# Rounded high and low parts for the u half of the gMLP projection, its first output rows, the attention output projection and half of the last queries

**Trace summary.** One profiled execution on the slowest core, in us unless ns is written; L12 is line 12 of the kernel. 1 busy time (PEld: TensorE's weight loads), 2 busy tenths in 40 slices (PEclk: granted clock), 3 DMA queues, 4 the chain that ended last, 5 costly groups with the idle time before them and its releaser, 6 DMA issues.

```text
span 1082.4 us, 11639 instructions; the slowest of 8 cores (1050.3 to 1082.4 us)
## 1 busy us (share of the span) xinstructions
PE 886.0 (82%) x2913; PEld 453.6 (42%) x2913; DVE 557.0 (51%) x1359; ACT 387.5 (36%) x1066; POOL 314.8 (29%) x293
## 2 busy tenths in 40 slices
PE   7999999886868686777677667778889899887997
PEld 6899754443424242423232112335334375432222
DVE  3513226545555555555555566645654432378784
ACT  4531012434343434343333344234434313234453
POOL 1100002423333323333323343323323100134672
PEclk8889999899989898999998998899989999999999
DMA  8997745999999999999999999999999878155400
GB/s 251 332 332 236 223 166 169 320 339 335 340 339 337 336 331 345 339 336 340 336 338 334 341 338 335 332 332 343 343 326 339 317 247 264 42 200 214 186 2 9
DMA packets 50146, 304.76 MB, mean 282 GB/s; under 512 B 11560, under 2 KB 11648, under 8 KB 14616
## 3 DMA queue, kind: packets, MB, share of 16 engines
q0 software_dynamic: 39984, 242.07, 65.4%
q1 hardware_dynamic: 10096, 61.94, 17.5%
HBM read 343.62 MB, written 2.62 MB: 320 GB/s over the span
## 4 chain that ended last, share of the span: by engine, by line
DMA 45%; PE 36%; DVE 7%; issue 6%; ACT 3%; POOL 1%; ACTq 0%; DVEq 0%; SPq 0%; POOLq 0%
DMA ring<-in_uv,expert 43%; PE ps L688 12%; PE ps L573 5%; PE ps L586 4%; DVE ring L1462 4%; PE ps L932 3%; DMA late<-in_uv,expert 2%; PE ps L541 2%; PE ps L543 2%; PE ps L542 2%; POOL ring L498 1%; PE ps L745 1%; PE ps L606 1%; ACT diag L1095 1%; PE ps L847 1%
## 5 line engine op out<-in xcount | busy, mean ns | idle before, releaser
L688 PE MATMUL ps<-ring,diag 128*128 128x512 f32 (+2 forms) x992 | 498.1, 643 | 157.5 <-ACT diag L1095 157.1
L498 POOL DMA_INDIRECT ring<-in_uv,expert x248 | 282.8, 1140 | 578.4 <-PE ps L688 439.6
L1462 DVE SCALAR_TENSOR_TENSOR ring<-ring,hrow 128x1024 f32<-128x1024 f32 x200 | 245.0, 1226 | 285.1 <-DMA ring<-in_uv,expert 282.4
L688 PEld LDWEIGHTS ps<-ring,diag 128*128 128x128 f32 (+2 forms) x992 | 161.5, 175 | 463.7 <-issue 462.9
L1087 ACT ACTIVATE coef<-coef,stat 128x1 f32<-128x1 f32 x208 | 61.2, 294 | 362.7 <-DVE ring L1462 340.4
L1089 ACT ACTIVATE coef<-coef,gate 128x1 f32<-128x1 f32 x264 | 77.7, 294 | 24.9 <-ACT coef L1087 0.7
L1462 DVE SCALAR_TENSOR_TENSOR ring<-ring,xr 128x1024 f32<-128x1024 f32 x48 | 57.4, 1223 | 12.7 <-DMA ring<-in_uv,expert 11.5
L586 PE MATMUL ps<-ring,uT 128*128 128x512 f32 (+1 forms) x128 | 59.2, 616 | 0.0
L1095 ACT ACTIVATE diag<-ident,coef 128x128 f32<-128x128 f32 x128 | 51.4, 402 | 19.0 <-ACT coef L1089 0.9
L1095 ACT ACTIVATE diag<-twin,coef 128x80 f32<-128x80 f32 (+1 forms) x136 | 48.0, 353 | 20.9 <-ACT coef L1089 0.9
L573 PE MATMUL ps<-xT,ring 128*128 128x208 f32 x256 | 50.5, 358 | 0.0
(11 more groups left out here) (263 smaller groups left out, 804.0 us busy)
## 6 DMA issues: line engine op xcount, KB each, us to landing
late<-in_peer_q SPq DMA_DIRECT2D x13, 1024.0 KB, 12.6
ring<-in_w_in_v SPq DMA_DIRECT2D x8, 1024.0 KB, 22.1
ring<-in_w_in_u SPq DMA_DIRECT2D x8, 1024.0 KB, 28.6
ring<-in_w_out SPq DMA_DIRECT2D x8, 1024.0 KB, 7.7
ring<-in_uv,expert POOLq DMA_INDIRECT x248, 18.8
ring<-in_peer_q SPq DMA_DIRECT2D x3, 1024.0 KB, 7.2
late<-in_w_k SPq DMA_DIRECT2D x3, 1024.0 KB, 11.3
late<-in_w_v SPq DMA_DIRECT2D x3, 1024.0 KB, 11.1
```

Source lines behind the costliest of these rows:

```text
L498: pool.indirect_dma_start(places(slot(n)), None, i[f"uv{layer}"], bass.IndirectOffsetOnAxis(expert[:, u, k:k + 1], 0), bounds_check=last_e ...
L688: last = pe.matmul(ps[0:outs, bank + half, :], diag[:, n % DIAGS, 0:outs], places(slot(n))[:, at:at + 512], start=(u == units[0] and k == ...
L1462: dve.scalar_tensor_tensor(out=places(slot(n))[:, 0:D], in0=places(slot(n))[:, 0:D], scalar=1.0, in1=h, op0=ALU.mult, op1=ALU.mult, accum_ ...
```

**Starting point.**

| | before |
|---|---|
| time, median of 3 runs | 1087.08 us (1086.73 to 1088.81) |
| the profiled execution's own time | 1083.95 us |
| its span, slowest of 8 cores | 1082.4 us (cores 1050.3 to 1082.4) |
| busy: PE, PEld, DVE, ACT, POOL | 886.0, 453.6, 557.0, 387.5, 314.8 us |
| chain that ended last, by engine | DMA 45%, PE 36%, DVE 7%, issue 6%, ACT 3% |
| granted TensorE clock, first three of 40 slices | 0.8, 0.8, 0.8 of full speed |

**Task.**

```python
def mixer_a(h, w_in, v_norm, w_s, b_s, w_out):
    z = jax.nn.gelu(h @ w_in)
    u, v = jnp.split(z, 2, axis=-1)
    v = rmsnorm(v, v_norm)
    ...
    gate = chunk_spatial_mix(v.reshape(B, L, A_GROUPS, A_GROUP_DIM), w_s, b_s).reshape(B, L, D_AV)
    out = (u * gate) @ w_out
    ...

def mixer_b(h, kv, w_q, w_o, slopes, attend):
    ...
    return merged.reshape(B, L, ATT_W) @ w_o

def peer_block(h, w_q, sub_keys, u_tab, v_tab):
    T = h.shape[0]
    q = (h @ w_q).reshape(T, PEER_HEADS, 2, D_HALF)
    ...
    a = jnp.einsum('td,thkd->thk', h, u_tab[expert]).astype(jnp.float32)
    coef = (g * jax.nn.gelu(a)).astype(h.dtype)
    return jnp.einsum('thk,thkd->td', coef, v_tab[expert])
```

**Modification.** u's projection now uses fp32r parts: hv_hi and hv_lo (the normed input) lie a fixed stride apart, so that one product with the high weights moves 2 x 208 columns (low part and high part side by side), and a second one with the low weights adds 208 columns onto the high part's half. ScalarE copies one half out of PSUM, VectorE adds the other, and GELU follows one chunk later. The first tile's output rows, the attention's output projection and the first two of four query pairs of the second layer become three fp32r products each. ScalarE makes the high parts, VectorE the low ones; for five of the sixteen chunks of the output rows GpSimd makes them. GpSimd also applies the masks to the gate's weights, which VectorE did. The gates run eight chunks behind u instead of six. One exponent on ScalarE moves behind the third query pair instead of the second, and one weight block waits for the first output rows instead of u. The second tile's output rows stay plain float32.

```diff
-LAG = 6
+GPSIMD_PARTS = (3, 6, 9, 12, 15)
+LAG = 8
...
+            pool.tensor_tensor(wsX[:], wsX[:], maskX[:].unsqueeze(1).broadcast_to((P, AG, P)), ALU.mult)
...
+            for k in GPSIMD_PARTS:
+                n, half = FIRST_BLOCK["w_out"] + k // 2, slice(k % 2 * D, (k % 2 + 1) * D)
+                pool.wait_ge(wout_high, k + 1)
+                pool.tensor_tensor(wout_lo[n % 2][:, half], places(PLACE_OF[n])[:, half], w_hi[:, n % 2, half], ALU.subtract).then_inc(wout_rest, 1)
...
-                out = ps[:, U_BANKS[f % 4], 0:T0]
+                out = ps[:, U_BANKS[f % 4], 0:2 * T0]
                 for c in range(DC):
...
-                    last = pe.matmul(out, places(r)[:, at:at + P], hvT[:, c, 0:T0],
-                                     start=(c == 0), stop=(c == DC - 1))
+                    pe.matmul(out, w_hi[:, n % 2, at:at + P], hv_both[:, :, c * TV:c * TV + T0], start=(c == 0), stop=False)
+                    last = pe.matmul(out[:, T0:2 * T0], w_lo[:, PLACE_OF[n], at:at + P], hv_hi[:, c, 0:T0], start=False, stop=(c == DC - 1))
...
+            def first_output_rows(f):
...
+                for cs in (slice(0, 512), slice(512, D)):
+                    out = ps[:, cs.start // 512, :]
+                    high, low = w_hi[:, n % 2, half][:, cs], wout_lo[n % 2][:, half][:, cs]
+                    pe.matmul(out, uT_hi[:, f, :], high, start=(f == 0), stop=False)
+                    pe.matmul(out, uT_hi[:, f, :], low, start=False, stop=False)
+                    last = pe.matmul(out, uT_lo[:, f, B0:T0], high, start=False, stop=(f == FC - 1))
+                last.then_inc(outx_full, 1)
...
-                    last = pe.matmul(ps[0:T1, n, :], oT[:, gc, :], places(r)[:, at:at + 512],
-                                     start=False, stop=(gc == AC - 1))
+                    pe.matmul(ps[0:T1, n, :], oT_hi[:, gc, :], wo_hi[:, gc // 2, cols], start=False, stop=False)
+                    last = pe.matmul(ps[0:T1, n, :], oT_hi[:, gc, :], low(PLACE_OF[FIRST_BLOCK["w_o"] + gc // 2])[:, cols],
+                                     start=False, stop=False)
...
+            for n in range(2):
+                for gc in range(AC):
+                    cols = slice(gc % 2 * D + n * 512, gc % 2 * D + (n + 1) * 512)
+                    last = pe.matmul(ps[0:T1, n, :], oT_lo[:, gc, :], wo_hi[:, gc // 2, cols], start=False, stop=(gc == AC - 1))
+                last.then_inc(x2_full, 1)
...
+                    if h < 2:
...
+                        for c in range(DC):
+                            pe.matmul(ps[0:T1, 4 + half, 0:256], hT1_hi[:, c, :], high[:, c], start=(c == 0), stop=False)
+                            pe.matmul(ps[0:T1, 4 + half, 0:256], hT1_hi[:, c, :], rest[:, c], start=False, stop=False)
+                        pe.wait_ge(hT1_made, 3)
+                        for c in range(DC):
+                            last = pe.matmul(ps[0:T1, 4 + half, 0:256], hT1_lo[:, c, :], high[:, c], start=False, stop=(c == DC - 1))
...
                 act.wait_ge(u_full, f + 1)
-                act.activation(uT[:, f, :], ps[:, U_BANKS[f % 4], 0:T0], ACT.Gelu_apprx_tanh).then_inc(u_moved, 1)
+                act.activation(uT[:, f, :], ps[:, U_BANKS[f % 4], 0:T0], ACT.Copy).then_inc(u_halved, 1)
+                if f:
+                    gelu_of_u(f - 1)
+                if f % 2 and f < 12:
+                    high_weights(V_BLOCKS + 2 + f // 2)
...
+            def sum_u(f):
+
+                dve.wait_ge(u_halved, f + 1)
+                dve.tensor_tensor(uT[:, f, :], uT[:, f, :], ps[:, U_BANKS[f % 4], T0:2 * T0], ALU.add).then_inc(u_summed, 1)
...
+            def split_u(f):
+
+                dve.wait_ge(u_high, f + 1)
+                dve.tensor_tensor(uT_lo[:, f, B0:T0], uT[:, f, B0:T0], uT_hi[:, f, :], ALU.subtract).then_inc(u_split, 1)
...
+            low_outputs(0)
             for nth in range(2):
...
+            low_outputs(1)
...
+            low_outputs(2)
+            for n in range(3):
+                low_queries1(n)
             own = slice(0, T1)
-            dve.wait_ge(x2_full, AC // 2)
+            dve.wait_ge(x2_full, 1)
             dve.tensor_copy(xq[:, 0:512], ps[own, 0, :]).then_inc(x2_moved, 1)
```

More of the change, by code:

```diff
@@ L225, in build @@
         assert end <= cursor["at"]
+        uT_at = end - 4 * FC * T0
         (S2, pT, dist, sel), end = share(places_at, ("S2", [P, 2, NG, T0]), ("pT", [P, 2, 2, NG * P]), ("dist", [P, NG, T0]),
@@ L234, in build, with low @@
         Ss = at_address("Ss", places_at + 4 * BLK * SS_PLACE, [NSR, SCOLS])
+        late_lo = at_address("late_lo", mixer_at, [P, PLACES - MIXER, BLK], F32R)
+        def low(r):
+            return w_lo[:, r, :] if r < MIXER else late_lo[:, r - MIXER, :]
+        wo_hi = at_address("wo_hi", places_at + 4 * BLK * 2, [P, 3, BLK], F32R)
+        q1_hi = [at_address(f"q1_hi{n}", places_at + 4 * BLK * r, [P, BLK], F32R) for n, r in enumerate((5, 6, 7, 0))]
+        (hT1_hi, hT1_lo), _ = share(places_at + 4 * BLK * 2, ("hT1_hi", [P, DC, T1]), ("hT1_lo", [P, DC, T1]), dt=F32R)
+        wout_lo = [at_address(f"wout_lo{n}", at, [P, BLK], F32R) for n, at in enumerate((mixer_at, cursor["at"] + 4 * 2 * D))]
+        uT_lo = at_address("uT_lo", uT_at, [P, FC, T0], F32R)
         xr_at = cursor["at"]
@@ L245, in build @@
         hvT = xT
+        HV_PARTS = (xr_at + 4 * 2 * D - mixer_at) // (4 * DC * TV)
+        hv_both = at_address("hv_both", mixer_at, [P, HV_PARTS + 1, DC * TV], F32R)[:, 0:HV_PARTS + 1:HV_PARTS, :]
+        hv_lo, hv_hi = (hv_both[:, part, :].rearrange("p (c t) -> p c t", c=DC) for part in range(2))
         w_hi = at_address("w_hi", cursor["at"], [P, 2, BLK], F32R)
+        uT_hi = at_address("uT_hi", cursor["at"] + 4 * 2 * BLK, [P, FC, P], F32R)
         w_lo = at_address("w_lo", places_at, [P, MIXER, BLK], F32R)
         (xq,), _ = share(cursor["at"], ("xq", [T1, D]))
+        oT_lo = at_address("oT_lo", cursor["at"] + 4 * D, [P, AC, T1], F32R)
         hT = place("hT", [P, DC, T0])
@@ L258, in build @@
         q0T = place("q0T", [P, HP, P])
-        oT, Qd = at_address("oT", cursor["at"] + 448, [P, AC, T1]), at_address("Qd", cursor["at"] + 2112, [P, AC, NSR])
+        oT_hi, Qd = at_address("oT_hi", cursor["at"] + 448, [P, AC, T1], F32R), at_address("Qd", cursor["at"] + 2112, [P, AC, NSR])
         qAT, qBT = place("qAT", [P, 2, PH, A]), place("qBT", [P, 2, PH, B0 - A])
         assert end <= cursor["at"]
-        (gmix,), end = share(cursor["at"], ("gmix", [P, 2, T0]))
         kT = place("kT", [P, AC, T0])
-        assert end <= cursor["at"]
-        (ws1, maskX, mask1), end = share(cursor["at"], ("ws1", [P, AG, N1]), ("maskX", [P, P]), ("mask1", [P, N1]))
+        (ws1, maskX, mask1, gmix), end = share(cursor["at"], ("ws1", [P, AG, N1]), ("maskX", [P, P]), ("mask1", [P, N1]), ("gmix", [P, 2, T0]))
         vrow = place("vrow", [P, 2, AW])
@@ L312, in build @@
         ones_set = sem("ones_set")
[L313 to L316, removed]
+        ms_ready, root_ready = sem("ms_ready"), sem("root_ready")
+        w_high, w_low, x_scaled, x_high, v_squares = (sem(n) for n in (
+            "w_high", "w_low", "x_scaled", "x_high", "v_squares"))
+        x_made, root_made, root_turned, root_placed = (sem(n) for n in ("x_made", "root_made", "root_turned", "root_placed"))
         v_full, v_moved, v_ready, ws_ready = (sem(n) for n in ("v_full", "v_moved", "v_ready", "ws_ready"))
+        u_halved, u_summed = sem("u_halved"), sem("u_summed")
+        u_high, u_split, wout_high, wout_low, wout_rest = (sem(n) for n in ("u_high", "u_split", "wout_high", "wout_low", "wout_rest"))
         u_full, u_moved, gate_full, gate_read, ug_ready, out_full = (sem(n) for n in (
@@ L340, in build @@
             "sm_full", "sm_out", "sm_in", "sm_exp", "sT_full", "sT_moved", "so_full", "so_moved", "sO_turned", "samples_placed"))
+        wo_high, wo_low, wo_read, q1_high, q1_low = (sem(n) for n in ("wo_high", "wo_low", "wo_read", "q1_high", "q1_low"))
         x2_full, x2_moved, hq_ready, hT1_full, hT1_made = (sem(n) for n in ("x2_full", "x2_moved", "hq_ready", "hT1_full", "hT1_made"))
@@ L562, in _ @@
             for f in range(FC):
-                r = arrived("w_in_u", f // 2)
+                n = FIRST_BLOCK["w_in_u"] + f // 2
+                pe.wait_ge(w_low, 2 * n + f % 2 + 1)
                 if f == 2:
@@ L642, in scores @@
                 last.then_inc(scores_full, 1)
+            def first_output_rows(f):
+                n, half = FIRST_BLOCK["w_out"] + f // 2, slice(f % 2 * D, (f % 2 + 1) * D)
+                pe.wait_ge(u_split, f + 1)
+                parts = [k for k in range(f + 1) if k in GPSIMD_PARTS]
+                if f in GPSIMD_PARTS:
+                    pe.wait_ge(wout_rest, len(parts))
+                else:
+                    pe.wait_ge(wout_low, f + 1 - len(parts))
+                for cs in (slice(0, 512), slice(512, D)):
[5 more added lines that the diff above has]
+                last.then_inc(outx_full, 1)
```

(166 more changed lines are left out.)

35 lines of the change are left out of this document (20 added, 15 removed).

**Estimate beforehand.** TensorE was taken to set the end where the change acts, through its nearly gapless products. Terms of -8.6 (u), -3 (first output rows) and -0.5 us (late part) gave about -12 us: 1075 us, range 1064 to 1088.

**After the run.** The edit cost 3.8% of the run time.

The changed kernel takes 1128.22 us (median of 10 runs, 1121.54 to 1154.0), the kernel before 1086.91 us beside it: the ratio is 1.0375, 95% interval 1.0352 to 1.0397. It is slower by 41 us. The 1154.0 us is an execution in which one die was granted a lower clock than the other (0.82 against some 0.92), and the ratio goes by executions without that. The profiled execution took 1132.87 us, with a span of 1131.1 us on its slowest core, core 7; on core 7 the kernel before had 1081.9 us.

A forecast was written before the change was run, and what follows sets the result against it.

The forecast's parts named there:

- The step that failed: First tile's output rows: 1.76 us a chunk becomes 1.43 us, 5 us less over sixteen, counted as 3 us.
- softer warning: u and the output rows: VectorE's queue paces them and little is gained; no separate chance given.
- the pair of 416 and 208 columns: u's products: 194 + 97 ns by columns, 37.3 us for 128 pairs, 11.6 us less.
- strongest other way: u: 208-column product at plain float32's pace (357 ns), u 70 us, kernel about 1100 us; no separate chance given.
- 8.6 were predicted: u's term in the sum, -8.6 us: 11.6 us less in products, with 3 us given back.
- the 3 us that the prediction gave back: u: allowance for VectorE and ScalarE making parts, summing halves and norming v in the same 40 us.
- passed on nearly one for one: Behind the mixer: a shorter mixer moves everything after it, as long expert gathers start only afterwards.
- 2 us late with its copy: Attention's output projection: VectorE makes two blocks' remainders and three of the queries' before copying the result, 2 us later.
- 2.6 us gained in the queries: Second layer's queries: four halves of 3.53 us become 24 products of about 120 ns, 2.6 us less.
- about -0.5 us in all: Late part, output projection and queries together: about -0.5 us.

**Why the prediction was wrong.**

**The main cause is the order of ScalarE's queue in the first tile's output rows.** ScalarE's high part of the weights for chunk f+4 may start only when TensorE has done chunk f, as it goes into the buffer that chunk f read. The rounding of u for chunk f+1, which TensorE needs next, stands behind it in the same queue. So nothing is made ahead: TensorE, ScalarE and VectorE each wait for the others. A turn is 4.90 us where the products of plain float32 took 1.76 us: 2.93 us of products, 1.06 us for a high part, 0.30 us each for u's rounding and its remainder, and the rest between them. The rows take some 72 us instead of 31. Rounding u two chunks ahead, with nothing else changed, brought the rows to 33.4 us and the kernel from 1.0375 to 1.0047 of the time before.

**The step that failed.** The prediction counted the first output rows as 3 us shorter. It priced them by busy time, six products of 239 ns a chunk (1.43 us) with VectorE about as full, and put the waits between the engines at nothing. They measured 41 us more instead (72.1 us against 31.2). The size of the sums was about right: with u rounded two chunks ahead, the exponents first and all remainders on VectorE, the rows took 28.8 us, 2.4 us less than before. But busy sums only bound a stage whose engines can run apart; they don't see a ring of waits through one in-order queue. The prediction's softer warning, that VectorE's queue might pace u and the rows, named the wrong queue for this loss and said that little would be gained, not that 41 us would be lost. It fits what is left once the ring is gone: in the run with 28.8 us VectorE paces the first half of the rows, at 2.17 us a chunk.

**Two things made turns longer.** The first is GpSimd's help. Five of the sixteen weight remainders are made on GpSimd, and each takes 2.34 us where VectorE takes 1.22. In the changed kernel each starts some 0.15 us before one of VectorE's small remainders of u, which then takes 2.33 us instead of 0.29 and ends 0.15 us behind it; such a turn is 6.9 us instead of 4.90. With all remainders on VectorE none of the sixteen small ones took more than 0.30 us. Timelines of GpSimd and of VectorE, changed kernel, core 7:

```profile
117.78 2.34 POOL L488 TENSOR_TENSOR wout_lo<-ring,w_hi 128x1024 fp32r<-128x1024 f32 x1 [22.14 <-ACT w_hi L1128]
134.51 2.34 POOL L488 TENSOR_TENSOR wout_lo<-ring,w_hi 128x1024 fp32r<-128x1024 f32 x1 [14.40 <-ACT w_hi L1128]
```

```profile
117.93 2.33 DVE L1465 TENSOR_TENSOR uT_lo<-uT,uT_hi 128x128 fp32r<-128x128 f32 x1 [0.70 <-ACT uT_hi L1150]
...
124.87 0.29 DVE L1465 TENSOR_TENSOR uT_lo<-uT,uT_hi 128x128 fp32r<-128x128 f32 x1 [2.64 <-ACT uT_hi L1150]
...
134.67 2.33 DVE L1465 TENSOR_TENSOR uT_lo<-uT,uT_hi 128x128 fp32r<-128x128 f32 x1 [3.77 <-ACT uT_hi L1150]
```

The Trainium skill, on the page "SBUF — State Buffer", section "Who interferes with whom", says that a VectorE instruction with two SBUF inputs contends with a GpSimd instruction that reads SBUF, that the port pair they share is an exclusive lock, and that the order of issue decides who is held up. The pairs at 117.78 and 134.51 us agree: 2.33 us beside GpSimd, 0.29 alone. The prediction counted GpSimd's five remainders as work taken off VectorE for nothing. Without them, and with ScalarE's order left as it was, the rows took 53.3 us and the kernel 1.026 times the kernel before.

The second is TensorE's clock. In the loop it stands idle for two fifths of the time (42.97 us busy in 72.10), the granted clock is 0.58 on average, and a product of 512 columns takes 0.43 us, the 1.2 GHz level; without GpSimd's remainders it stood at 0.87 and most products took 0.23 us. Six products a chunk make 6 x 0.20 = 1.2 us of the turn. It is no separate cause here: with u rounded ahead, and nothing else changed, the clock in the rows was 0.95.

**u: the price held at full clock, the gain got lost.** The prediction took 291 ns for the pair of 416 and 208 columns. At full clock a chunk of eight pairs and its gate came every 2.85 us, where plain float32 needed 3.26 us; the pair takes about 300 ns. So the slow form of the 208-column product, which the prediction named as its strongest other way, did not show (by the prediction's own figures that way comes to some 1108 us, 33 us above its forecast, and not to about 1100). All of u took 47.0 us instead of 53.3, about 6 us less where 8.6 were predicted. What it missed lies at the start: the first nine chunks took 26.8 us, where 72 pairs of 291 ns make 21.0, and the 3 us that the prediction gave back for the making of parts did not cover that. The clock (0.83 there) is hardly the reason, for with both orders of ScalarE changed this stretch took 26.0 us on core 7 at a granted clock of 1.00: TensorE was busy for 22.2 us of it and waited 3.8 us for VectorE, for low parts of the weights and the norm of v. And nothing of the 6 us reached the rows: the first row product started at 120.52 us, as before at 120.27, because the weights' high parts, u's rounding and GpSimd's first remainder come only behind u: 6.1 us with TensorE nearly idle. With all remainders on VectorE this gap was 2 us shorter. A shorter stage gives nothing when the next one isn't ready.

**The late part.** That what the mixer loses or gains is passed on nearly one for one held: 43.1 us of delay behind the rows were 44.05 us at the last keys. For the rest the prediction had VectorE 2 us late with its copy of the attention output projection's result, 2.6 us gained in the queries, and about -0.5 us in all. On core 7 the queries gave 2.5 us, and the projection 0.9 (9.5 us instead of 10.44); there, where the projection itself was late, the copy started ahead of the last product's end. On core 6 the late copy came as predicted: it starts 2.0 us after the start of the projection's last product (950.6 and 948.6 us), and from the projection's first product to the turn behind it core 6 needs 12.2 us, before 11.8. It is as late on cores 6 and 7 of every other variant that was run. What was not seen is that ScalarE's first high part of the attention's output weights stands ahead of the softmax exponents in its queue, and waits 19.1 us for a load that lands at 938.8 us. The kernel before waited 17.0 us there too, for the exponents' input; now the exponents start only at 940.81 us, though their input is there at 936.7. With the clock that fell behind it (0.71 from 946 to 969 us), this moved the projection's start 8 us further on core 7. But core 6, with the same order, lost nothing there (30.8 us from the last keys to the projection, 31.0 before), and with the exponents put first the kernel took 1.0415 (1.0371 to 1.0459) of the time before, no less than without. So it is a delay that some cores show, and not shown to be a part of the 41 us.

**What is left.** With u ahead, the exponents first and all remainders on VectorE the kernel took 0.9942 (0.9911 to 0.9973) of the time before. So the three-product form can pay here, though 0.6% is about half of what was forecast; the order of the queue and GpSimd's help turned it into a loss. With the same orders and GpSimd's five remainders kept it took 1.0080 of it. Why these two stand 1.4% apart, where the traces show 7 us (0.7%), stays open, as they ran on different chips.

**What to carry to other kernels.**

When a stage gets shorter products and more making of parts, don't price it by busy sums alone: write each engine's queue for one turn of the loop, and look for an instruction that waits for this turn's product and stands ahead of what the next turn needs. If there is one, the turn costs the sum of all engines, not the largest; put what the next turn needs ahead of it. Before giving elementwise work to GpSimd, see what VectorE reads at that time: here the loan stopped the lender.

**What was not expected of the hardware.**

A VectorE instruction of 0.29 us took 2.33 us beside a GpSimd subtraction of 2.34 us, also in the run with u ahead, where GpSimd's operations came at other times (2.47 us at 123.80 us). The hold works both ways: in that run one GpSimd subtraction started at 122.80 us, 0.14 us behind a VectorE remainder of two SBUF inputs (1.22 us), and took 3.32 us instead of 2.34. And a queue's order alone moved the granted clock of a stage from 0.58 to 0.95.
